# Half of one expert's down-projection load issued as eight transfers of eight partitions

## The chip, the cores and the metric

One Trainium2 chip, one core. The metric is device time in microseconds of one execution of the whole program; a version's time is the median of its runs. Lower is better. "Span" is the time from the first to the last instruction of the one execution that was profiled. TensorE (PE) multiplies matrices, ScalarE (ACT), VectorE (DVE) and GpSimd (POOL) do the rest, and SyncE (SP) issues nearly all transfers from HBM into the on-chip memory (SBUF, 128 partitions, here one big tensor named `arena`). Sixteen DMA engines carry out the transfers.

## The reference

Two blocks over 256 tokens of width 1024 in float32. The first has two layers of three attention branches. The second has a neighbourhood attention and a gated linear recurrence, and ends with a mixture of 16 experts in which each expert takes its 32 best tokens. The change lies in the experts:

```
xs = jax.vmap(lambda hb, ib: hb[ib])(h, idx)                     # 16 experts x 32 tokens x 1024
hid = (jax.nn.silu(jnp.einsum('becd,edf->becf', xs, w_gate))
       * jnp.einsum('becd,edf->becf', xs, w_up))                 # 16 x 32 x 2752
y = jnp.einsum('becf,efd->becd', hid, w_down) * gate[..., None]  # 16 x 32 x 1024
```

Each expert has three float32 matrices of 2752 x 1024 numbers, 11.3 MB each, 33.8 MB for one expert and 541 MB for all. Each is used for 32 tokens once.

## The kernel before

The program runs the two layers of the first block, the mixing part of the second and then the experts, one after the other, from about 1040 us on. All weights of the experts stream through a ring of `MRING = 7` slots in SBUF, each 128 partitions by 5504 floats. `MLOADS` is the list of the ring's loads in order. For each expert but the first it holds eight loads for gate and up, in pairs (`gate`, `up`) of 128 x 5504 floats (2752 KB), and then five loads for the down matrix, `(e, "down", 0)` to `(e, "down", 4)`. The first three of the five are one transfer of 128 x 4096 floats each (2048 KB, 16 KB in each partition; a partition holds four consecutive rows of the matrix, so a transfer reads one contiguous piece of HBM). The fourth is two transfers, the fifth three. `DOWN_PARTS` says so: `(1, 1, 1, 2, 3)`.

SP's loop over `MLOADS` (line 2406 on) first waits until the matmuls have used up the load that lay in the same slot seven loads ago, and then issues the load's transfers:

```
reader_of, count_of = USED[n - MRING]
used = {"rows": rows_used, "gate_up": gu_done, "down": dn_done}[reader_of]
sp.wait_ge(used.sem, used.at(0, count_of))
```

Every transfer adds 16 to the slot's semaphore when it has landed. `FULL[n]` is the count that the slot has when load n is complete, worked out by `slots_full` from `PARTS`, the number of transfers of each load. TensorE waits on it in `arrived`:

```
pe.wait_ge(moe_full[n % MRING], FULL[n])
```

TensorE's loop for an expert: gate and up products (lines 2547 and 2551) for eight pieces of the contraction, the scatter of the expert before it (L2498), transposes of the hidden values (L2516), the down products (L2579) for the five down loads, and a remainder (L2587, L2588). ACT and DVE do the gate function in between (L2598 to L2612, L2668 to L2682).

Two transfers of the program's earlier part are used below, because they are narrow: line 1219 writes a table to HBM from 12 partitions of `arena`, and line 1239 loads four pieces of 32 partitions each. Both are issued by GpSimd.

Of the kernel before, what the change touches and what calls it, by code (L numbers as in the profile page):

```python
# [14 lines left out]
P = 128  # L15
D = 1024
# [20 lines left out]
NE, CAP, FF = 16, 32, 2752  # L37
SLOT = 4 * 512
RING = 6
MRING = 7  # L40
# [424 lines left out]
def expert_loads():  # L465

    loads, used = [], []
    rows = 0
    for e in range(NE):
        for n in range(8):  # L470
            loads.append((e, "both", n) if e == 0 else (e, ("gate", "up")[n % 2], n // 2))
            done = n < 7 if e == 0 else n < 6
            if done and (e == 0 or n % 2 == 0):
                rows += 1
            used.append(("rows", rows) if done else ("gate_up", 3 * e + 3))
        for n in range(5):
            loads.append((e, "down", n))
            rows += n < 3
            used.append(("rows", rows) if n < 3 else ("down", e + 1))
    return loads, used  # L480


def slots_full(loads):

    total, full = [0] * MRING, []
    for n, (_, kind, i) in enumerate(loads):
        total[n % MRING] += 16 * PARTS(kind, i)
        full.append(total[n % MRING])
    return full


def PARTS(kind, i):

    if kind == "down":
        return DOWN_PARTS[i]
    return 2 if kind == "both" else 1


DOWN_PARTS = (1, 1, 1, 2, 3)
MLOADS, USED = expert_loads()  # L500
FULL = slots_full(MLOADS)
MLOAD_OF = {x: n for n, x in enumerate(MLOADS)}


def blocks_kernel(nc, A, out):
# [4 lines left out]
    with ExitStack() as ctx:  # L510
# [3 lines left out]
        def sem(name):  # L514
            return ctx.enter_context(nc.semaphore(name))
# [169 lines left out]
        def made(l, j):  # L685

            return (l + 1) * NJOB + j + 1
# [62 lines left out]
        @block.sync  # L750
        def _(sp):

            sp.sem_inc(job_done.sem, NJOB - PRE)
            for s_ in (*bank_read, misc_read, pt_done):
                sp.sem_inc(s_.sem, 1)

            for i in range(MOD_LOADS):
                if i >= RING:
                    sp.wait_ge(job_done.sem, made(0, FIRST_MODS.index(("ada", (i - RING) // 2)) - PRE))
                s_ = i % RING  # L760
                src = A["w_mods"][0, 512 * (i % 2):512 * (i % 2) + 512, 512 * (i // 2):512 * (i // 2) + 512]
                sp.dma_start(view(ring[:, s_, :], 4, 512), src.rearrange("(k p) c -> p k c", p=P)).then_inc(ring_full[s_], 16)
            for l in range(LAYERS):
                for i, (name, r, k, c0, w) in enumerate(LOADS):

                    if i - RING in GATE_LOADS:
                        half_read = gate_read if GATE_LOADS[i - RING] == 1 else gate_sum
                        sp.wait_ge(half_read.sem, half_read.at(l, 2))
                    elif i >= RING:
                        sp.wait_ge(job_done.sem, made(l, LAST_USER[i - RING]))  # L770
                    elif l > 0:
                        sp.wait_ge(job_done.sem, made(l - 1, LAST_USER[i - RING + NLOAD]))
                    else:
                        sp.wait_ge(job_done.sem, made(0, FIRST_MODS.index(("ada", (MOD_LOADS + i - RING) // 2)) - PRE))
                    s_ = (MOD_LOADS + i) % RING
                    sp.dma_start(view(ring[:, s_, 0:k * w], k, w), dram(name, l, r, k, c0, w)).then_inc(ring_full[s_], 16)
# [3 lines left out]
        def _(pe):  # L780
# [31 lines left out]
            for l in range(LAYERS):  # L812
# [3 lines left out]
                def slot(i):  # L816

                    if i not in waited:
                        waited.add(i)
                        pe.wait_ge(ring_full[(MOD_LOADS + i) % RING], 16 * (l * (NLOAD // RING) + (MOD_LOADS + i) // RING + 1))  # L820
                    _, _, k, _, w = LOADS[i]
                    return view(ring[:, (MOD_LOADS + i) % RING, 0:k * w], k, w)
# [847 lines left out]
        def _(pe):  # L1670
            waited = set()

            def slot(i):
                if i not in waited:
                    waited.add(i)
                    pe.wait_ge(ring_full[PLACE2[i][0]], 16 * (L2 * (NLOAD // RING) + PLACE2[i][1] + 1))
                _, _, k, _, w = LOADS2[i]
                return view(ring[:, PLACE2[i][0], 0:k * w], k, w)
# [708 lines left out]
        moe_full = [sem(f"expert_slot_full{i}") for i in range(MRING)]  # L2387
# [15 lines left out]
        @block.sync  # L2403
        def _(sp):

            for n, (e, kind, i) in enumerate(MLOADS):
                if n == 0:
                    sp.wait_ge(in2.sem, in2.at(0, 2 * HG_H))
                elif n == 3:
                    sp.wait_ge(hg2.sem, hg2.at(0, 2))  # L2410
                elif n == 4:
                    sp.wait_ge(job_done.sem, made(L2, JOB2["oT", 1]))
                elif n == 5:
                    sp.wait_ge(job_done.sem, made(L2, JOB2["wo2", 3]))
                elif n == 6:
                    sp.wait_ge(wsq.sem, wsq.at(0, 4))
                    sp.wait_ge(routed.sem, routed.at(0, 2))
                elif n >= MRING:
# [3 lines that stand above are left out]
                s_ = n % MRING  # L2422
                if kind == "down":
                    w_, slot = A["w_down_2"][0, e], mslot[s_]
                    if i < 4:
                        r0 = i // 2 * HALF + 4 * P * (i % 2)
                        sp.dma_start(slot[:, 0:4 * D], w_[r0:r0 + 4 * P, :].rearrange("(p k) c -> p (k c)", k=4)).then_inc(moe_full[s_], 16)
                    else:
                        for hf in range(2):
                            r0 = hf * HALF + 8 * P  # L2430
                            sp.dma_start(slot[:, 2 * D * hf:2 * D * hf + 2 * D],
                                         w_[r0:r0 + 2 * P, :].rearrange("(p k) c -> p (k c)", k=2)).then_inc(moe_full[s_], 16)
                    if i == 3:
                        sp.dma_start(slot[:, 4 * D:4 * D + 512],
                                     w_[FF - 64:FF, :].rearrange("r (h c) -> (r h) c", h=2)).then_inc(moe_full[s_], 16)
                    elif i == 4:
                        sp.dma_start(slot[:, 4 * D:5 * D], w_[LAST:HALF, :]).then_inc(moe_full[s_], 16)
                elif kind == "both":
                    for k, name in enumerate(("w_gate_2", "w_up_2")):
                        src = A[name][0, e, 2 * P * (i // 2):2 * P * (i // 2) + 2 * P, :].rearrange("(p k) c -> k p c", k=2)[i % 2]  # L2440
                        sp.dma_start(mslot[s_][:, FF * k:FF * k + FF], src).then_inc(moe_full[s_], 16)
                else:
                    src = A["w_gate_2" if kind == "gate" else "w_up_2"][0, e, 2 * P * i:2 * P * i + 2 * P, :]
                    sp.dma_start(mslot[s_], src.rearrange("(p k) c -> p (k c)", k=2)).then_inc(moe_full[s_], 16)

            for t in range(2):
                for c in range(2):
                    a = slice(512 * c, 512 * c + 512)
                    sp.wait_ge(fin_x.sem, fin_x.at(0, 2 * t + c + 1))
                    sp.dma_start(out[0, t * P:t * P + P, a], xv[:, t, a]).then_inc(out_done, 16)  # L2450
            sp.wait_ge(out_done, 64)
# [306 lines left out]
```

## Time and profile before

| | |
|---|---|
| median of 3 runs | 2347.01 us (2346.2 to 2348.6) |
| the profiled execution's own time | 2345.47 us |
| its span | 2343.7 us |
| granted TensorE clock, mean | 0.888 of full speed |
| TensorE matmul busy | 1808.4 us, 77% |
| DVE, ACT, POOL busy | 22%, 12%, 3% |
| HBM read | 709.02 MB |

The profiled execution is 1.5 us below the median of the three runs. In the profile, a busy share is that of the whole span; the page also has rows of 40 slices in tenths, of which each is 58.6 us. A wait is named by the line that waited and by what ended the wait. "To landing" is the time from the issue of a transfer to the last of its semaphore's increments, so it includes the time that the transfer stood behind others.

### The profile page before, as it was taken

The page shows a single profiled execution, that of the slowest core. Times are in us where ns is not written, and L with a number is a line of the kernel's source. Part 1 is how long each engine was busy: PE and PEld are TensorE (multiplying, and loading weights), DVE is VectorE, ACT ScalarE, POOL GpSimd, SP SyncE. Part 2 cuts the span into 40 slices and gives each one's busy share as a digit, 9 for nine tenths or more (in the row PEclk, how much of TensorE's full clock was granted, in tenths as well). Part 3 has the DMA queues.
Part 4 walks back from the last instruction along what each step waited for, and adds up shares of the span by engine and source line. Part 5 has one row for each costly group of instructions (what it writes and reads, how often), then busy time and mean ns, then how long its engine had stood idle before and what let it go on. Part 6 is the DMA issues. An engine that isn't in the chain of part 4 may idle for free.

```text
span 2343.7 us, 23974 instructions
## 1 busy us (share of the span) xinstructions
PE 1808.4 (77%) x10388; PEld 1018.3 (43%) x10388; DVE 524.9 (22%) x1136; ACT 287.4 (12%) x710; POOL 61.9 (3%) x101
## 2 busy tenths in 40 slices
PE   6999999999999999989666575656666665666666
PEld 3767785867786677554212121212221222222212
DVE  1234323234313337753000010000010000000001
ACT  1122211113220112311000000000000000000001
POOL 1000000000000300110000000000000000000000
PEclk9999999999999999999878787877787877788778
DMA  9664453443464341378999999999999999999996
GB/s 301 214 202 144 171 181 112 150 175 138 171 222 135 123 144 37 106 289 363 427 428 425 429 429 427 425 430 428 427 427 429 428 427 428 429 427 427 429 428 265
DMA packets 126223, 714.38 MB, mean 305 GB/s; under 512 B 11545, under 2 KB 16089, under 8 KB 96303
## 3 DMA queue, kind: packets, MB, share of 16 engines
q1 hardware_dynamic: 117568, 697.07, 73.4%
q10 hardware_dynamic: 6279, 9.88, 1.3%
q0 software_dynamic: 2272, 5.90, 1.1%
q8 instruction: 83, 1.36, 0.2%
q14 instruction: 21, 0.17, 0.0%
HBM read 709.02 MB, written 3.80 MB: 304 GB/s over the span
## 4 chain that ended last, share of the span: by engine, by line
PE 48%; DMA 46%; DVE 3%; SPq 1%; ACT 1%; issue 1%; POOL 0%; DVEq 0%; ACTq 0%
DMA arena<-in_w_up_dram 22%; DMA arena<-in_w_down_dram 20%; PE banks L830 14%; PE banks L2547 5%; PE banks L1723 4%; PE banks L918 4%; PE banks L1732 3%; PE banks L2579 2%; PE banks L926 2%; DMA arena<-in_w_mods_dram 2%; PE banks L2587 2%; PE banks L835 2%; DMA arena<-in_w_in_dram 1%; PE banks L946 1%; PE banks L1765 1%; PE banks L974 1%
## 5 line engine op out<-in xcount | busy, mean ns | idle before, releaser
L2547 PE MATMUL banks<-arena 128*32 128x512 f32 (+2 forms) x3072 | 418.1, 682 | 330.1 <-DMA arena<-in_w_up_dram 330.1
L2547 PEld LDWEIGHTS banks<-arena 128*32 128x32 f32 x3072 | 131.5, 132 | 587.1 <-issue 579.7
L830 PE MATMUL banks<-arena 128*128 128x256 f32 x1536 | 346.7, 382 | 7.6 <-DMA arena<-in_w_in_dram 7.6
L830 PEld LDWEIGHTS banks<-arena 128*128 128x128 f32 x1536 | 287.9, 191 | 50.3 <-DMA arena<-in_w_in_dram 8.8
L2579 PE MATMUL banks<-arena 128*32 128x512 f32 x1280 | 205.0, 792 | 95.2 <-DMA arena<-in_w_down_dram 95.2
L2675 DVE SCALAR_TENSOR_TENSOR arena<-arena,banks 64x512 f32<-64x512 f32 (+1 forms) x48 | 30.5, 635 | 517.9 <-ACT arena L2598 516.9
L2579 PEld LDWEIGHTS banks<-arena 128*32 128x32 f32 x1280 | 44.3, 132 | 229.9 <-DMA arena<-in_w_down_dram 129.7
L2598 ACT ACTIVATE arena<-banks 64x512 f32<-64x512 f32 (+1 forms) x48 | 26.6, 555 | 818.9 <-PE banks L2547 817.6
L1723 PE MATMUL banks<-arena 128*128 128x256 f32 x512 | 113.7, 380 | 1.4 <-DVE arena L2120 0.7
L1723 PEld LDWEIGHTS banks<-arena 128*128 128x128 f32 x512 | 95.9, 190 | 16.1 <-issue 3.8
L2682 DVE COPY arena<-banks 128x512 f32<-128x512 f32 x16 | 11.1, 692 | 350.1 <-PE banks L2588 350.1
L918 PE MATMUL banks<-arena 128*128 128x256 f32 x384 | 83.4, 379 | 1.7 <-DVE arena L1482 1.7
L918 PEld LDWEIGHTS banks<-arena 128*128 128x128 f32 x384 | 72.8, 190 | 12.3 <-issue 2.5
L1732 PE MATMUL banks<-arena 128*128 128x512 f32 x160 | 69.8, 593 | 0.0
L2668 DVE COPY arena<-banks 128x256 f32<-128x256 f32 x16 | 6.8, 425 | 258.4 <-PE banks L2485 258.4
L2498 PE MATMUL banks<-arena 128*128 128x512 f32 x128 | 60.0, 611 | 0.8 <-ACT arena L2612 0.8
L926 PE MATMUL banks<-arena 128*128 128x512 f32 x128 | 55.4, 593 | 3.5 <-DVE arena L1501 3.5
L2551 PE MATMUL banks<-arena 128*32 128x128 f32 x512 | 55.3, 295 | 0.0
L2516 PE MATMUL banks<-arena 64*128 64x64 f32 x176 | 30.1, 289 | 31.0 <-DVE arena L2677 31.0
L2612 ACT COPY arena<-banks 128x512 f32<-128x512 f32 x16 | 9.4, 585 | 327.9 <-PE banks L2588 327.9
L1129 ACT ACTIVATE arena<-arena 128x256 f32<-128x256 f32 x64 | 32.0, 500 | 118.1 <-DVE arena L1410 67.9
L2551 PEld LDWEIGHTS banks<-arena 128*32 128x32 f32 x512 | 34.4, 123 | 27.0 <-issue 8.9
(334 smaller groups left out, 1688.6 us busy)
## 6 DMA issues: line engine op xcount, KB each, us to landing
arena<-in_w_gate_dram SPq DMA_DIRECT2D x60, 2752.0 KB, 35.7
arena<-in_w_up_dram SPq DMA_DIRECT2D x60, 2752.0 KB, 32.7
arena<-in_w_down_dram SPq DMA_DIRECT2D x64, 2048.0 KB, 32.0
arena<-in_w_in_dram SPq DMA_DIRECT2D x68, 1024.0 KB, 7.7
arena<-in_w_mods_dram SPq DMA_DIRECT2D x48, 1024.0 KB, 7.3
arena<-in_w_down_dram SPq DMA_DIRECT2D x32, 1024.0 KB, 27.0
arena<-in_w_out_dram SPq DMA_DIRECT2D x12, 1024.0 KB, 5.7
arena<-in_w_gate_dram SPq DMA_DIRECT2D x8, 1376.0 KB, 9.6
```

The lines of the kernel that those rows point to most:

```text
L830: mm = pe.matmul(b[:, i * S:i * S + S], w, rhs[:, kt, :], start=kt == 0, stop=kt == 7)
L835: mm = pe.matmul(outp, cols(slot(i0 + kt // 4)[:, kt % 4, :]), rhs[:, kt, :], start=kt == 0, stop=kt == 7)
L918: mm = pe.matmul(b[:, i * S:i * S + S], w[:, k, c:c + P], zv[:, 4 * br + k, :], start=k == 0, stop=k == 3)
L926: mm = pe.matmul(b, hTv[:, kt, t * P:t * P + P], slot(loads[0] + kt // 4)[:, kt % 4, :], start=kt == 0, stop=kt == 7)
L1129: ins = nc.scalar.activation(Ev[:, u % 3, t * S:t * S + S], src, ACT.Exp, bias=nmx[:, u % 3, t:t + 1], scale=QK ** -0.5 if kind == "mla" e ...
L1723: mm = pe.matmul(b[:, i * S:i * S + S], slot(loads[kt // 4])[:, kt % 4, c0:c0 + P], rhs[:, kt, :], start=kt == 0, stop=kt == 7)
L1732: mm = pe.matmul(b, lhs[:, kt, (n % 2) * P:(n % 2) * P + P], slot(loads[kt // 4])[:, kt % 4, :], start=kt == 0, stop=kt == 7)
L2498: mm = pe.matmul(acc[2 * t + c], GT[:, e % 2, t * P:t * P + P], Y[:, 512 * c:512 * c + 512], start=e == 0, stop=e == NE - 1, skip_group_ch ...
L2547: mm = pe.matmul(bank[pc][32 * g:32 * g + 32, 0:w_], xsT[:, kt, CAP * e4:CAP * e4 + CAP], (wg if g < 2 else wu)[:, c:c + w_], start=kt == ...
L2551: mm = pe.matmul(bank[pc][32 * g:32 * g + 32, LAST - c0:w], xsT[:, kt, CAP * e4:CAP * e4 + CAP], (wg if g < 2 else wu)[:, FF - 64:FF].unsq ...
L2579: mm = pe.matmul(bank[c][32 * g:32 * g + 32, :], hTv3[:, j, 32 * hf:32 * hf + 32], w_[:, 512 * c:512 * c + 512], start=(g, c) not in start ...
L2587: pe.matmul(bank[c][0:32, :], hTv3[:, 10, 0:32], lo[:, 512 * c:512 * c + 512], start=False, stop=True)
```

## The change

For one load of one late expert, `(13, "down", 0)` (expert 13 of 0 to 15), the single transfer of 128 partitions is replaced by nine transfers: one of the partitions 0 to 63, and eight of eight partitions each for 64 to 127. Source, destination and bytes are the same. `PARTS` learns which load has nine transfers, so `FULL` of that load and of all later loads in its slot grows by 8 x 16.

```
+++ after.py
-    for n, (_, kind, i) in enumerate(loads):
-        total[n % MRING] += 16 * PARTS(kind, i)
+    for n, (e, kind, i) in enumerate(loads):
+        total[n % MRING] += 16 * PARTS(e, kind, i)
...
-def PARTS(kind, i):
+def PARTS(e, kind, i):
 
     if kind == "down":
-        return DOWN_PARTS[i]
+        return DOWN_PARTS[i] + (len(NARROW) - 1 if (e, i) == NARROW_AT else 0)
     return 2 if kind == "both" else 1
 
 
 DOWN_PARTS = (1, 1, 1, 2, 3)
+NARROW = [(0, 64)] + [(p, p + 8) for p in range(64, P, 8)]
+NARROW_AT = (NE - 3, 0)
...
                     if i < 4:
                         r0 = i // 2 * HALF + 4 * P * (i % 2)
-                        sp.dma_start(slot[:, 0:4 * D], w_[r0:r0 + 4 * P, :].rearrange("(p k) c -> p (k c)", k=4)).then_inc(moe_full[s_], 16)
+                        rows = w_[r0:r0 + 4 * P, :].rearrange("(p k) c -> p (k c)", k=4)
+                        for a, b in NARROW if (e, i) == NARROW_AT else [(0, P)]:
+                            sp.dma_start(slot[a:b, 0:4 * D], rows[a:b]).then_inc(moe_full[s_], 16)
```

What SP issues for expert 13, in the order of its program, before the change (the last `up` load and then the five down loads; the four transfers of 128 x 4096 are the loads 0 to 3):

```order
L2444 DMA arena<-in_w_up_dram 128x5504
L2427 DMA arena<-in_w_down_dram 128x4096 x4
L2434 DMA arena<-in_w_down_dram 128x512
L2431 DMA arena<-in_w_down_dram 128x2048 x2
L2437 DMA arena<-in_w_down_dram 128x1024
```

And the same place of the changed kernel, whose lines are numbered four higher:

```order
L2448 DMA arena<-in_w_up_dram 128x5504
L2431 DMA arena<-in_w_down_dram 64x4096
L2431 DMA arena<-in_w_down_dram 8x4096 x8
L2431 DMA arena<-in_w_down_dram 128x4096 x3
L2438 DMA arena<-in_w_down_dram 128x512
L2435 DMA arena<-in_w_down_dram 128x2048 x2
L2441 DMA arena<-in_w_down_dram 128x1024
```

One transfer has become one of 64 partitions and eight of 8; nothing else on SP moved, and the instructions of the other engines are the same.

## Rows read from the trace of the kernel before

**Rows 1.** The page: span; busy tenths and rates in 40 slices.
```profile
span 2343.7 us, 23974 instructions
...
PE   6999999999999999989666575656666665666666
...
DMA  9664453443464341378999999999999999999996
GB/s 301 214 202 144 171 181 112 150 175 138 171 222 135 123 144 37 106 289 363 427 428 425 429 429 427 425 430 428 427 427 429 428 427 428 429 427 427 429 428 265
```

**Rows 2.** Busy time by windows: each engine, TensorE's clock, DMA share, GB/s.
```profile
500.00:600.00 100.00, 98.27 (x502) 75.93 (x504) 41.42 (x117) 27.93 (x86) 0.70 (x1) 1.00 0.40 142
...
1200.00:1600.00 400.00, 247.29 (x1716) 87.33 (x1712) 29.98 (x53) 18.56 (x50) 0.00 (x0) 0.78 1.01 427
...
2110.00:2170.00 60.00, 37.15 (x283) 13.47 (x277) 4.76 (x8) 3.13 (x9) 0.00 (x0) 0.80 1.01 427
```

**Rows 3.** Waits of TensorE from 900 us on: total us, times, longest us.
```profile
PE banks L2547 <- DMA arena<-in_w_up_dram: 330.1, 60, 9.3
PE banks L2579 <- DMA arena<-in_w_down_dram: 95.2, 32, 4.3
PE banks L2516 <- DVE arena L2677: 31.0, 48, 0.8
```

**Rows 4.** Timeline of SP around the changed load: start us, us, what.
```profile
2110.85 0.33 SPq L2444 DMA_DIRECT2D arena<-in_w_up_dram  x1
2111.22 22.93 SPq L2427 DMA_DIRECT2D arena<-in_w_down_dram  x4
2134.19 0.43 SPq L2434 DMA_DIRECT2D arena<-in_w_down_dram  x1
```

**Rows 5.** The changed load's own transfer (line 2427, from 2111 to 2112 us).
```profile
L2427 SPq DMA_DIRECT2D arena<-in_w_down_dram x1: 432/432/432, 2111.2 to 2111.2; - x1
...
DMA to landing us min/median/max: 32.8/32.8/32.8
```

**Rows 6.** Timeline of TensorE for expert 13's down products and the next expert.
```profile
2150.85 7.06 PE L2579 MATMUL banks<-arena 128*32 128x512 f32 x48
2159.51 1.92 PE L2579 MATMUL banks<-arena 128*32 128x512 f32 x16 [1.60 <-DMA arena<-in_w_down_dram]
2165.73 3.54 PE L2579 MATMUL banks<-arena 128*32 128x512 f32 x16 [4.30 <-DMA arena<-in_w_down_dram]
...
2178.93 1.93 PE L2547 MATMUL banks<-arena 128*32 128x512 f32 x8 [7.95 <-DMA arena<-in_w_up_dram]
```

**Rows 7.** The end of the chain that ended last: start us, us, what.
```profile
2293.83 31.23 DMA arena<-in_w_down_dram
2325.06 0.04 issue
2325.10 2.77 PE banks L2579 x16
```

**Rows 8.** The page's DMA issues, three kinds: KB each, median us to landing.
```profile
arena<-in_w_out_dram SPq DMA_DIRECT2D x12, 1024.0 KB, 5.7
...
arena<-t_rows POOLq DMA_DIRECT2D x4, 576.0 KB, 9.1
...
t_rows<-arena POOLq DMA_DIRECT2D x1, 768.0 KB, 12.9
```

**Rows 9.** Line 1239: duration ns, first and last start us; least, median, longest landing.
```profile
L1239 POOL DMA_DIRECT2D arena<-t_rows x4: 617/621/694, 117.2 to 119.1; - x4
...
DMA to landing us min/median/max: 5.7/9.1/12.7
```

**Rows 10.** Timeline of SP from 110 to 135 us: all that it issued there.
```profile
126.45 6.89 SPq L776 DMA_DIRECT2D arena<-in_w_in_dram  x5
```

**Rows 11.** The page's DMA queues: packets, MB, share of 16 engines' span.
```profile
q1 hardware_dynamic: 117568, 697.07, 73.4%
...
q8 instruction: 83, 1.36, 0.2%
```

## The prediction, made before the changed kernel ran

> **What bounds the kernel now.** I read the page's rows of 40 slices first. Up to about 1050 us TensorE is busy nine tenths and the DMA engines about half. From slice 19 on the DMA row stands at 9 and the rate at 425 to 430 GB/s in every slice but the last, while TensorE is at 5 to 6 tenths [rows 1]. The windows say the same more sharply: 142 GB/s with TensorE busy 98.27 of 100 us in one window, 427 GB/s at a DMA share of 1.01 and TensorE busy 62% in the expert stage [rows 2]. So from about 1110 us on the kernel runs at the pace of its weight stream. The waits confirm it: TensorE waited 330.1 us for up weights, 95.2 us for down weights, and 31.0 us for DVE, the next kind [rows 3]. 427 GB/s over 16 engines is 26.7 GB/s for each engine.
>
> At the changed place the queue is deep. Expert 13's first down transfer is issued at 2111.22 us [rows 4] and lands 32.8 us later, at 2144.0 [rows 5]. Alone, its 2.10 MB would take 4.9 us at 427 GB/s; the rest is the line of earlier transfers. Its own reader starts at 2150.85 without a wait, so this load has 6.8 us to spare. But TensorE waits for transfers that stand behind it: 1.60 and 4.30 us for later down loads of the same expert and 7.95 us for the next expert's weights [rows 6]. Each engine of the sixteen always has a line of work, so time that is lost there is not won back by anything later. The chain that ended last has a transfer in it until 2325.06 us and 18 us of tail after it [rows 7]. A delay of the stream by x us is therefore x us of the kernel's time, with the 6.8 us of slack of no use, since it belongs to this one load alone.
>
> **The change part by part.**
>
> *Issue.* SP issues nine transfers instead of one. One of them costs 0.43 us of SP's time [rows 5], eight more are 3.5 us. SP was held from 2111.22 to 2134.19 over four such instructions, mostly waiting for slots [rows 4], and at least 25 us of transfers are in line. Behind the nine stand SP's next loads, whose issue is gated by slots that come free later. Cost 0; without that cover it would be 3.5 us.
>
> *The partitions 0 to 63.* One transfer of half the bytes. I know no row for 64 partitions beside a full stream. Taken at full rate its cost is 0; at the worst, if half the width means half the rate (below), 1.05 MB at 213 GB/s take 4.9 instead of 2.5 us, +2.5 us. I take 0, since over 16 engines each still has its share of the bytes to write, and keep the 2.5 us for the range.
>
> *The eight pieces.* Each is 8 x 16 KB = 131 KB. The trace of before has no transfer of 8 partitions, but two narrow kinds, both big enough to be read as a rate. Line 1239 loads four pieces of 32 partitions, 590 KB each [rows 8], with nothing of SP's between 110 and 126 us to disturb them [rows 10]. The first, issued at 117.2, landed after 5.7 us at 122.9; the last, issued at 119.1, landed after 12.7 us at 131.8 [rows 9] (I take the least landing for the first and the longest for the last). Three pieces in 8.9 us are 199 GB/s: less than half of 427, 6.2 GB/s per partition. Line 1219 reads 12 partitions, 786 KB, and needs 12.9 us [rows 8]. A wide 1.05 MB transfer needs 5.7 us [rows 8], of which 2.46 us is data at 427 GB/s and so some 3.2 us start and completion; leaving these off, 786 KB in 9.7 us are 81 GB/s, 6.8 GB/s per partition. So 32 and 12 partitions give nearly the same rate per partition, while 128 are held by the 26.7 GB/s of each engine. I carry this on to 8 partitions at 6.5 GB/s: 52 GB/s, 2.5 us for a piece, 20.2 us for eight one after the other. The same half takes 2.46 us now. **The sum: 20.2 - 2.5 = +17.7 us** on every engine that carries the pieces. The bounds: +21.1 - 2.5 = 18.6 at 6.2 GB/s, 19.3 - 2.5 = 16.8 at 6.8 GB/s; with the 2.5 us of the first half on top 21.1; and from below 0, when nothing is narrow about them (in a full queue the engines have other transfers to run, while they wait).
>
> The Trainium skill states a cause for such rates. By "SBUF — State Buffer", section "Door 1: The DMA port swizzle", four neighbouring partitions (with the four 32 further on) lie behind one of 16 ports of about 27 GB/s. By that rule a piece of eight neighbours goes through two ports, takes 2.4 us, and the eight together come to 16.9 us more than now (an estimate from that page). The rows on 32 and 12 partitions agree with it within a tenth; that a full stream runs beside the pieces, no row here shows.
>
> Why should the price not be hidden by the engines' other work? I assume that each engine takes its line in order; the queueing time of 32.8 us fits that. If a piece is shared out over eight engines, each of these has eight rows of 16 KB to write, one of each piece, into the same eight partitions as its seven neighbours at that moment; it can't pass to the next load before. The other eight engines run on, but a load is complete only when the last engine has delivered. So the slowest engines set the time, and they lose the 17.7 us once. Against the median of the runs, 2347.0 + 17.7 = **2364.7 us**; against the profiled execution 2345.5 + 17.7 = 2363.2, and the span goes from 2343.7 to 2361.4. I forecast in terms of the median.
>
> **The rivals.**
>
> *B, partly hidden, about 2355 us.* The pieces write different partitions one after the other. If the engines are not in step, one is at piece 3 while another is still at piece 2, and two pieces share 16 partitions' rate: 104 GB/s, 10.1 us for all, +7.6 us. A second thing acts the same way: the page has 83 instruction fetches that take 0.2% of 16 engines' span, 75 engine-us [rows 11]. Should they fall on some engines alone, say eight, these are up to 9.4 us behind the others, and if the pieces go to the other eight, a part of the loss falls into that lead: 17.7 - 9.4 = +8.3. For it: nothing holds the engines together in a deep queue. Against it: all share one rate, and a slow piece makes those behind it catch up. Together both could bring it down to +3; I put the case at 2350 to 2360 with 2355 as its middle.
>
> *C, no price of width, 2347 to 2349.5 us.* In a full queue the width might not count, because the pieces flow beside other transfers that use the rest of the partitions. Then what is left is on how many engines a piece is spread. On all 16 it is 0: 2347.0. On eight, the second half takes 1.05 MB at 8 x 26.7 = 213 GB/s, 4.9 instead of 2.5 us: +2.5, 2349.5. For it: a DMA share of 1.01 leaves each engine's time as the one thing that is short. Against it: the 199 GB/s of 32 partitions, where also nothing else was short. The Trainium skill ("DMA: Bandwidth & Descriptors", section "Why a DMA increments its semaphore by 16 and not by 1") says that a transfer runs on the largest number of engines up to 16 that divides its outermost size, and on the lowest-numbered. By this rule it is eight engines, and the same ones for each of the eight pieces; no row shows which engines a transfer used.
>
> *D, faster, 2344.5 us.* If the instruction fetches burden the very engines that the pieces do not use, and width costs nothing, the late engines get 2.5 us less to carry, and the early ones have room for 2.5 more: 2347.0 - 2.5. For it: rows 11, if fetches are uneven. It decides only where the fetch-burdened engines are more than 2.5 us behind and rival C's view of width holds. It stays inside 0.2%.
>
> *E, dearer than the sum, about 2371 us.* The engines that do not carry the pieces also write into these partitions, for their own later loads, and take a share of their rate. With five writers where I counted four, a piece takes 2.5 x 5/4 = 3.15 us, eight 25.2 us: +22.7, 2369.7, and up to 2.5 us for the first half.
>
> **How the numbers follow.** 0.2% is 4.7 us, about what a measurement of this kernel can tell from no change; so the border to slower is 2351.7 us. Chances: the forecast (2359 to 2368) 0.37; B 0.25, of which a fifth lies under the border; C 0.25; D 0.06; E 0.07. Slower is 0.37 + 0.20 + 0.07, 0.64. The same is 0.05 + 0.25 and most of D, 0.33. Faster by over 4.7 us needs more relief than D can give: 0.03. The range from 2347 to 2369 leaves out most of E, D and that part of C in which the runs scatter downwards (the runs before scatter by 2.4 us), about 0.19.
>
> **What would show it.** In the changed kernel's profile, the GB/s row should dip in the slice around 2140 to 2170 us: 7.6 MB (17.7 us at 427 GB/s) are missing if all engines wait, about half of that if eight run on. TensorE's waits for down weights should grow by most of 17 us, near 2145 to 2170 us, at the down products of expert 13 or at the first products of expert 14; before 2140 us nothing should differ. After that each expert should take as long as before, and the tail after the last landing should be 18 us as before. SP's nine issues should show 0.43 us each and no wait of TensorE that ends with them. If the pieces' landing is within 3 us of what 32.8 us would give, width costs nothing and C holds. If the delay at expert 13 is there but smaller at the end, an uneven load on the engines took part of it. The prediction is wrong, above all, if the price per partition does not carry over from 32 and 12 partitions in an empty queue to 8 in a full one.

## The result

The changed kernel took 2364.97 us (median of 6 runs, 2362.81 to 2366.7), the kernel before 2346.86 (6 runs, 2345.35 to 2348.95): +18.1 us, ratio 1.0074 with a 95% interval of 1.0064 to 1.0084. Slower, and within 0.3 us of the forecast. The experiments show that this was partly luck: one of the two terms of the sum was wrong by 7.6 us, and what the parts cost together made up for it.

The page of the changed kernel, span and slices, beside [rows 1]:

```profile
span 2364.6 us, 23982 instructions
...
DMA  9664453443464341388999999999999999999996
GB/s 303 208 200 143 163 183 113 153 175 140 160 226 144 105 143 36 109 309 363 428 427 426 428 428 428 427 428 427 428 426 429 427 427 426 429 427 325 429 427 258
```

One slice of the expert stage, the 37th, fell to 325 GB/s; the others of that stage are within 7 GB/s of before, the last included. The DMA row doesn't show it: it stays at 9. Windows of 10 us tell more (busy time of each engine, clock, DMA share, GB/s):

```profile
2120.00:2130.00 10.00, 3.94 (x52) 1.81 (x42) 0.00 (x0) 0.00 (x0) 0.00 (x0) 0.88 1.00 427
2130.00:2140.00 10.00, 7.79 (x56) 2.94 (x56) 0.00 (x0) 0.00 (x0) 0.00 (x0) 0.61 1.02 354
2140.00:2150.00 10.00, 0.00 (x0) 0.00 (x0) 0.00 (x0) 0.00 (x0) 0.00 (x0) 0.74 1.04 207
2150.00:2160.00 10.00, 5.65 (x41) 2.03 (x45) 0.00 (x0) 0.18 (x1) 0.00 (x0) 0.58 0.98 209
2160.00:2170.00 10.00, 6.31 (x47) 2.58 (x39) 3.85 (x6) 2.95 (x9) 0.00 (x0) 0.76 0.98 336
2170.00:2180.00 10.00, 6.02 (x36) 1.01 (x32) 0.00 (x0) 0.00 (x0) 0.00 (x0) 0.73 1.01 420
```

For 20 us the stream ran at half its rate, with all DMA engines busy. In the last five windows 6.1 MB are missing against 427 GB/s, 14.3 us' worth. Where TensorE felt it, from the timeline of the changed kernel and, for the same instruction group, of the kernel before (start us, us, and in brackets the idle time before it):

```profile
2154.35 4.54 PE L2551 MATMUL banks<-arena 128*32 128x512 f32 x24 [14.46 <-DMA arena<-in_w_up_dram]
```
```profile
2139.31 2.74 PE L2547 MATMUL banks<-arena 128*32 128x512 f32 x9 [5.57 <-DMA arena<-in_w_up_dram]
```

These are the last gate and up weights of expert 13. They stand ahead of the changed load in the line, and the wait for them was 8.9 us longer. What was narrow has slowed what was wide and in front of it. That is the observation from which the theory below comes.

The totals of the waits, beside [rows 3], hide the loss:

```profile
PE banks L2551 <- DMA arena<-in_w_up_dram: 333.7, 60, 14.5
PE banks L2583 <- DMA arena<-in_w_down_dram: 97.2, 34, 4.4
```

Together 5.6 us more than before, where the span has 20.9 more. TensorE's busy time is up by 16 us (1824.5 against 1808.4 on the page) at a mean granted clock of 0.882 instead of 0.888; idle time plus busy time is fixed by the span, and matmuls that take longer eat the idle time. The longest single wait, 14.5 instead of 9.3 us, is the row that tells.

The profiles also differ before the change. In the profiled execution of the changed kernel SP issued the first expert load (the first of these rows) 5.7 us later than in that of before (the second):

```profile
1046.72 0.34 SPq L2445 DMA_DIRECT2D arena<-in_w_gate_dram  x1
```
```profile
1041.00 0.34 SPq L2441 DMA_DIRECT2D arena<-in_w_gate_dram  x1
```

The twelve kernels below have this issue between 1040.60 and 1047.51 us, with no relation to their edit. So for one profile I also give the **stage time**, from this issue to the last landing (the end of the last transfer in the chain). Before: 2325.06 [rows 7] - 1041.00 = 1284.1. The changed kernel's chain has

```profile
2316.04 29.95 DMA arena<-in_w_down_dram
2345.99 0.04 issue
```

and so 2345.99 - 1046.72 = 1299.3, +15.2 us. It is one execution of each, free of what happens before the experts; how far it scatters by itself was not measured.

### The profile page after: what moved, and what is told of

It is laid out like the page before. It is cut to its first block, busy times and chain, and to the rows that moved or that the text cites. A ratio compares the mean times of both kernels' runs of the same rounds, so it can differ in the third digit from the quotient of the medians.

```text
span 2364.6 us, 23982 instructions
## 1 busy us (share of the span) xinstructions
PE 1824.5 (77%) x10388; PEld 1024.3 (43%) x10388; DVE 525.0 (22%) x1136; ACT 287.7 (12%) x710; POOL 61.9 (3%) x101
## 4 chain that ended last, share of the span: by engine, by line
PE 48%; DMA 46%; DVE 3%; SPq 1%; ACT 1%; issue 1%; POOL 0%; DVEq 0%; ACTq 0%
DMA arena<-in_w_up_dram 22%; DMA arena<-in_w_down_dram 21%; PE banks L832 14%; PE banks L2551 5%; PE banks L1725 4%; PE banks L920 4%; PE banks L1734 3%; PE banks L928 2%; PE banks L2583 2%; DMA arena<-in_w_mods_dram 2%; PE banks L837 1%; PE banks L2591 1%; DMA arena<-in_w_in_dram 1%; PE banks L948 1%; PE banks L1767 1%; PE banks L976 1%
## 5 line engine op out<-in xcount | busy, mean ns | idle before, releaser
L2551 PE MATMUL banks<-arena 128*32 128x512 f32 (+2 forms) x3072 | 425.0, 691 | 333.7 <-DMA arena<-in_w_up_dram 333.7
L2602 ACT ACTIVATE arena<-banks 64x512 f32<-64x512 f32 (+1 forms) x48 | 26.7, 556 | 830.0 <-PE banks L2551 828.7
L2555 PEld LDWEIGHTS banks<-arena 128*32 128x32 f32 x512 | 34.7, 124 | 28.0 <-issue 10.1
```

The costliest lines, as they stand in the source:

```text
L2551: mm = pe.matmul(bank[pc][32 * g:32 * g + 32, 0:w_], xsT[:, kt, CAP * e4:CAP * e4 + CAP], (wg if g < 2 else wu)[:, c:c + w_], start=kt == ...
L2555: mm = pe.matmul(bank[pc][32 * g:32 * g + 32, LAST - c0:w], xsT[:, kt, CAP * e4:CAP * e4 + CAP], (wg if g < 2 else wu)[:, FF - 64:FF].unsq ...
```

## The experiments

All were run beside the kernel before, and the medians' differences are against its median of the same series (2346.98 for e1 to e4, 2347.41 for e5 to e8, 2347.64 for e9 to e12).

| | place, pieces | median, difference | ratio (95%) | stage time, difference |
|---|---|---|---|---|
| changed kernel | 13: 64 + 8 x 8 | +18.1 | 1.0074 (1.0064 to 1.0084) | +15.2 |
| e1_columns | 13: nine of 128 partitions | +1.2 | 1.0007 (0.9997 to 1.0017) | +0.7 |
| e2_two_halves | 13: 64 + 64 | +14.1 | 1.0056 (1.0040 to 1.0073) | +14.6 |
| e3_strided | 13: 64 + 8 x 8, four apart | +15.5 | 1.0067 (1.0051 to 1.0084) | +15.0 |
| e4_all_eights | 13: 16 x 8 | +20.3 | 1.0082 (1.0067 to 1.0097) | +17.3 |
| e5_early_eights | 2: 64 + 8 x 8 | +16.6 | 1.0065 (1.0048 to 1.0082) | +17.7 |
| e6_early_halves | 2: 64 + 64 | +5.4 | 1.0020 (1.0011 to 1.0030) | +6.9 |
| e7_only_low | 13: 64, rest left out | +5.1 | 1.0024 (1.0015 to 1.0034) | +6.0 |
| e8_only_eights | 13: 8 x 8, rest left out | +12.0 | 1.0046 (1.0031 to 1.0061) | +14.7 |
| e9_early_strided | 2: 64 + 8 x 8, four apart | +11.0 | 1.0040 (1.0029 to 1.0052) | +9.3 |
| e10_early_all_strided | 2: 16 x 8, four apart | +11.9 | 1.0047 (1.0032 to 1.0062) | +10.5 |
| e11_early_all_eights | 2: 16 x 8 | +15.5 | 1.0065 (1.0048 to 1.0082) | +18.6 |
| e12_early_sixteens | 2: 64 + 4 x 16 | +7.9 | 1.0037 (1.0022 to 1.0051) | +9.2 |

An interval here is 4.5 to 8 us wide, so neighbours in the table often can't be told apart.

**e1_columns: the same number of transfers and bytes, none narrow.**

```
-NARROW = [(0, 64)] + [(p, p + 8) for p in range(64, P, 8)]
+NARROW = [(0, 2 * D)] + [(c, c + D // 4) for c in range(2 * D, 4 * D, D // 4)]
...
+                            sp.dma_start(slot[:, a:b], rows[:, a:b]).then_inc(moe_full[s_], 16)
```

> The same load again as nine transfers, and the second half of its bytes again as eight pieces of 128 KB, but cut along the free dimension: one transfer of 128 partitions x 2048 floats and eight of 128 partitions x 256 floats. Theory W (width: the pieces are slow because few partitions take them): no price of width is left, 0 to +1 us against the kernel before, the 1 for rows of 1 KB. Theory T (each extra transfer in the stream costs a fixed time, 18.1 / 8 = 2.3 us): +18 us as in the changed kernel. Theory C (only the number of engines): 0.

+1.2 us, with an interval from -0.7 to +4.0. Eight more transfers cost nothing that is clear of the noise, and Theory T (+18) falls; the price is in the partitions. The stream does have a small dip here too, 360 GB/s at a DMA share of 0.89 from 2130 to 2140 us and 1.1 MB missing in 30 us, so a small price isn't excluded.

**e2_two_halves: the upper half left whole.**

```
-NARROW = [(0, 64)] + [(p, p + 8) for p in range(64, P, 8)]
+NARROW = [(0, 64), (64, P)]
```

> The load as two transfers of 64 partitions each, so the first of the nine is kept and the eight pieces are one. Theory W by rate per partition (64 partitions at 6.2 to 6.8 GB/s are 400 to 435 GB/s, that is full rate): 0. Theory P, a form of W (what counts is not the number of partitions but how many groups of four neighbours at a distance of 8 x 4 are written at once, and 64 neighbouring partitions have no more such groups than 32): each half at half rate, 2 x 2.5 = +4.9 us, a little less if the rest of the stream covers it. Theory T: +2.3 us. Theory C: 0, since 64 divides over 16 engines.

+14.1 us: none of the theories. Two transfers of 64 partitions, each half of the load, cost over three quarters of what the changed kernel lost, and three times what half a rate for 2.1 MB would be. Its windows:

```profile
2130.00:2140.00 10.00, 5.43 (x51) 2.19 (x41) 0.00 (x0) 0.00 (x0) 0.00 (x0) 0.84 1.07 272
2140.00:2150.00 10.00, 0.00 (x0) 0.00 (x0) 0.00 (x0) 0.00 (x0) 0.00 (x0) 0.50 0.97 183
2150.00:2160.00 10.00, 7.65 (x64) 3.50 (x64) 3.68 (x6) 2.26 (x5) 0.00 (x0) 0.83 0.98 215
```

**e3_strided: the eight partitions of a piece four apart.**

```
+NARROW = [(0, 64, 1)] + [(a + j, a + 32, 4) for a in (64, 96) for j in range(4)]
...
+                            sp.dma_start(slot[a:b:st, 0:4 * D], rows[a:b:st]).then_inc(moe_full[s_], 16)
```

> As in the changed kernel, nine transfers and eight pieces of eight partitions, but the eight partitions of a piece are four apart (64, 68, ..., 92, then 65, 69, ... and the same from 96 on) and no longer neighbours. Theory W by the number of partitions alone: +18 us as in the changed kernel. Theory P (neighbours share a way in): the eight engines of a piece write into eight groups, each shared with one other engine at most; a row of 16 KB takes twice 0.61 us, eight rows 9.8 us instead of 2.5 to 4.9, so about +5 to +10 us. Theory T: +18 us. Theory C: +2.5 us.

+15.5, outside P's 5 to 10, between the two halves and the changed kernel, and not to be told from either. At this place most of the price is there as soon as a transfer has 64 partitions or fewer, so the test is blunt here, and it is repeated at expert 2 below.

**e4_all_eights: the lower half in eights too.**

```
+NARROW = [(p, p + 8) for p in range(0, P, 8)]
```

> The whole load in sixteen pieces of eight neighbouring partitions. Theory W and T: twice the price of the changed kernel, +36 us. Theory P with other writers counted (the engines that do not carry the pieces write into the upper 64 partitions and are in the way there only): the first eight pieces are cheaper than the last eight, in all +24 to +30 us. Theory C: +4.9 us.

+20.3: twice the pieces, only 2 us more. A price per piece or per narrow byte is out (W and T, 36 us), and P as I had it is missed too.

**The lag.** After these four I looked for what lasts 28 us in e2. The views show no single DMA engine, but the trace records each of a transfer's 16 semaphore increments and every row that an engine writes. I grouped the increments of wide gate and up loads that had landed before the narrow load was reached. For such loads the times of the 16 increments after the first, in ns, are:

```
e2, expert 13: 0 103 206 628 842 1022 1231 1642 | 6494 6551 6600 6691 6851 7956 8022 8737
e6, expert 2:  0 105 142 211 223 254 319 352 605 694 1209 1561 1585 1941 1959 2017
```

Late in the stream the 16 increments have split into eight that lead and eight that come 6 to 7 us later; early, all are within 2 us. I take each increment for one engine.

The split is there without any narrow load. In the kernel before, the increments of a wide load stand 2.0 us apart at 1140 us, 2.5 at expert 2, 8.5 at expert 13 and 10.1 at the end, the leading eight always within 2.3 us of each other. The rise goes in steps, and the steps have a companion: between 1130 and 2310 us I compared the 120 gate and up loads each with the next. The sum of the 16 times rose by more than 1 us 37 times, and in 35 of these cases an instruction fetch (16 KB, about 1.07 us, the kind of [rows 11]) started between the two loads' late increments; of the other 82 cases 80 had none, and the sum stayed within 0.7 us. I read from it that the fetches put eight engines behind, about 1.75 us of summed lag for each.

In the changed kernel the last wide load ahead of the narrow one, the `up` load issued at 2116.72 us, shows the two groups parted:

```
before,  issued 2110.85, us after issue: first 19.82, eighth 22.05 | ninth 26.33, last 28.33
changed, issued 2116.72, us after issue: first 19.59, eighth 23.73 | ninth 33.28, last 37.50
```

The first six increments are within 0.5 us of those before; the late group's come 7 to 9 us later. And the durations of single rows (16 KB rows belong to down loads, 22 KB rows to wide gate and up loads) are:

```
before, 2110 to 2170 us: 16 KB median  615 ns; 22 KB median  820 ns
e2,     2134 to 2144 us: 16 KB median 1206 ns; 22 KB median 1607 ns
e5,     1270 to 1288 us: 16 KB median 1856 ns
e9,     1268 to 1282 us: 16 KB median 1226 ns
e11,    1270 to 1288 us: 16 KB median 1434 ns
```

In e2 rows of the narrow load and rows of wide loads took twice as long at the same time. (e5, e9 and e11 come below.) That gave **theory L**: while some engines work on the narrow load, they also halve the rate of those that are still at a wide one; with the engines 8.7 us apart this happens twice, first as the leaders pass through the narrow load and then as the others do. e5 and e6 repeat the edits at expert 2.

**e5_early_eights and e6_early_halves: the change, and e2, at expert 2.**

```
-NARROW_AT = (NE - 3, 0)
+NARROW_AT = (2, 0)
```

> The changed kernel's nine transfers, but for expert 2 instead of expert 13. By now the two 64-wide halves alone cost 14 us at expert 13, far more than 4.9 us. Theory L (lag): while an engine works on a narrow transfer, it also slows the wide transfer that another engine is still at; late in the stream the 16 engines stand up to 8 us apart, so that first one group's narrow part slows all, and then the other's. At expert 2 they stand about 2 us apart and meet the narrow part together: +6 to +11 us instead of +18. Theory W (a fixed price of the pieces themselves, wherever they stand): +18 us again, since nothing later wins time back.

> The two 64-wide halves, but for expert 2. Theory L: close to twice 2.5 us, +5 to +8 us. A fixed price of two 64-wide transfers: +14 us as at expert 13.

The halves: +5.4 instead of +14.1, intervals well apart, and close to the 4.9 us of half rate for 2.1 MB. The eights: +16.6, where L expected at most 11. The windows of e5 and then of e6 show the difference:

```profile
1260.00:1270.00 10.00, 3.07 (x32) 0.99 (x24) 0.00 (x0) 0.00 (x0) 0.00 (x0) 0.84 1.04 339
1270.00:1280.00 10.00, 7.24 (x60) 2.89 (x60) 2.69 (x4) 2.04 (x4) 0.00 (x0) 0.76 1.08 151
1280.00:1290.00 10.00, 1.27 (x7) 0.97 (x7) 1.16 (x3) 1.09 (x5) 0.00 (x0) 0.58 0.95 147
```
```profile
1260.00:1270.00 10.00, 2.47 (x12) 0.68 (x16) 0.00 (x0) 0.00 (x0) 0.00 (x0) 0.61 1.04 295
1270.00:1280.00 10.00, 8.07 (x71) 4.14 (x67) 3.85 (x6) 3.13 (x9) 0.00 (x0) 0.84 0.97 274
1280.00:1290.00 10.00, 5.64 (x40) 0.86 (x32) 0.00 (x0) 0.00 (x0) 0.00 (x0) 0.87 0.99 421
```

Eights hold the whole stream down to 147 GB/s, a third, for 20 us; halves to about two thirds for less. So the eights do have a price of their own, and L alone is not enough. Where the engines are together, as I read it, this price is seen clean; at expert 13 the lag has put another one over it.

**e7_only_low and e8_only_eights: one part of the change alone.** Both leave out the other half of the load.

```
e7: +NARROW = [(0, 64)]
e8: +NARROW = [(p, p + 8) for p in range(64, P, 8)]
```

> Leaves work out: of the load (13, down, 0) only the partitions 0 to 63 are loaded, as one transfer, and the other 64 keep what an earlier load left there. 1.05 MB less are 2.5 us less at 427 GB/s. The prediction's view (a 64-wide transfer costs nothing extra): -2.5 us. Theory L (half of the two halves' price each): 14 / 2 - 2.5 = +4.5 us.

> Leaves work out: of the load (13, down, 0) only the partitions 64 to 127 are loaded, in the eight pieces, and the other 64 keep what an earlier load left there. The prediction's view (the eight pieces carry the whole price): 17.7 - 2.5 = +15 us. Theory L (the first 64-wide transfer has about 7 of the 18 us): 18 - 7 - 2.5 = +8.5 us.

+5.1 and +12.0. With the 2.5 us of bytes that each leaves out, the first transfer of 64 partitions costs 7.6 us and the eight pieces 14.5. Together 22.1, so the parts would overlap by some 4 us in the changed kernel. This is rough: by the stage times the two are 8.5 and 17.2, against 15.2 for both together. That the first transfer has a price of several us is clear of the noise; how much of the rest is the pieces' own and how much overlaps is not.

**e9 to e12, at expert 2: which partitions, how many, how wide.** e9 is e3's list and e12 has `[(0, 64)] + [(p, p + 16) for p in range(64, P, 16)]`; e11 is e4's list; e10 is

```
+NARROW = [(a + j, a + 32, 4) for a in (0, 32, 64, 96) for j in range(4)]
```

> At expert 2, where the engines meet the narrow load almost together: one transfer of partitions 0 to 63, then eight pieces of eight partitions that are four apart. Theory W (a rate per partition, whichever they are): +16.6 us as for pieces of eight neighbours at the same place. Theory P (neighbours share a way in, in groups of four with the four 32 further on; a row then takes as many times 0.61 us as engines write into its group): each group has two writers, the piece's and the one of the running wide load, eight rows x 1.22 = 9.8 us for the pieces and 2.4 for the first half, less 4.9 now: +7 to +10 us.

> At expert 2, the whole load in sixteen pieces of eight partitions that are four apart, on both halves. Theory W: twice the price per partition, +33 us. Theory P: sixteen rows for each of eight engines, eight of them (lower half) at most shared with each other, eight shared with the engines of the upper half: +8 to +12 us, hardly more than e9 although twice as many pieces.

> At expert 2, the whole load in sixteen pieces of eight neighbours. Theory W: +33 us. Theory P: four engines of a piece write into one group. Lower half: four writers, 8 rows x 2.4 us = 20; upper half: these and one engine of the running load, more; pieces that are not in step bring it down: +18 to +32 us, and clearly more than e10 with its sixteen pieces of the same size.

> At expert 2, the upper half in four pieces of sixteen neighbours instead of eight of eight. Theory W: 16 partitions at 6.5 GB/s are 104 GB/s, 2.5 us a piece, four of them 10 us instead of 2.5, and 2.5 for the first half: +10 us. Theory P: on 16 engines a row each, four engines in a group as before but half as many rows for each: +5 to +8 us. Theory T (a price per piece, 2.3 us): +9 us.

e9: +11.0 (stage time +9.3) where the same pieces of neighbours in e5 gave +16.6 (+17.7). Same number of transfers, of partitions in each, and of bytes; only which eight partitions go together differs. The intervals of the two ratios overlap by 1 us, but the slowest of seven runs of e9 (2359.97) is faster than the fastest of four of e5 (2362.75), the stage times are 8 us apart, rows took 1226 instead of 1856 ns, and the windows of e9 have no 147:

```profile
1270.00:1280.00 10.00, 8.47 (x64) 3.69 (x56) 3.57 (x6) 2.15 (x5) 0.00 (x0) 0.76 1.01 215
1280.00:1290.00 10.00, 6.70 (x35) 1.56 (x35) 0.28 (x1) 0.99 (x5) 0.00 (x0) 0.58 0.99 387
```

P's range for e9, 7 to 10, holds by the stage time and is missed by 1 us by the median. e10: sixteen such pieces, +11.9 (+10.5), hardly more than eight. Theory W's +33 is out, P's 8 to 12 holds. e11, sixteen pieces of neighbours: +15.5 (+18.6), again far from 33. P wanted 18 or more; the stage time is there, the median is not. That it lies above e10 holds for the stage time (8 us); of the medians the intervals overlap. P counted four writers and 2.4 us for a row of e11, and the rows took 1.43 us; nor did sixteen pieces of neighbours cost more than the eight of e5. So P has the direction for neighbours, but not the size. e12: +7.9 (+9.2) fits W and T, and lies at P's upper edge; it decides nothing.

## Why the prediction came out

*The kernel is held by its weight stream, and a loss in it is not won back.* Right. The tail after the last landing is 18.6 us in both profiles (2343.7 - 2325.06 and 2364.6 - 2345.99), the rate is back at 420 and 436 GB/s right after the dip, and at expert 2, over 1000 us before the end, the loss was still there (e5, e6). The 6.8 us of slack of the changed load were of no use. (One reading of the rows is off by a slice: the 19th has 363 GB/s and a DMA digit of 8 [rows 1], and the full stream starts with the 20th. Nothing in the sum rests on it.)

*Issue at no cost.* Right: the first nine issues took 3.48 us of SP's time,

```profile
2117.09 3.48 SPq L2431 DMA_DIRECT2D arena<-in_w_down_dram  x9
```

and e1, with as many, lost 1.2 us (-0.7 to +4.0) for issue and short rows together.

*The partitions 0 to 63: 0, at worst 2.5 us.* **This term was wrong.** Alone it costs 7.6 us (e7), three times my worst case. I had priced the transfer's own bytes at half rate and left out that it slows other transfers, among them those ahead of it in the line.

*The eight pieces: 17.7 us (16.8 to 18.6).* Alone they cost 14.5 us by the median of e8 and 17.2 by its stage time, so this term was near, and 3.2 us too large at most by these two. In the medians the errors, +7.6 and -3.2, and the overlap of -4 of the parts add up to nothing: the first term's error was cancelled by things that the sum didn't have, which is luck. That a rate per partition carries over from 32 and 12 partitions was the reasoning behind the number, and that rule is refuted: by it e10 and e11 would have cost 33 us, and they cost 11.9 and 15.5. What the narrow rows of the trace before showed was, as I read them now, not a rate per partition but the sharing of groups. For those two kinds, made of neighbours, both give nearly the same number.

*What takes its place.* Theory P: four neighbouring partitions, with the four that lie 32 further on, have one way in, and rows that go into one such group at the same time share its 26.7 GB/s. For it: neighbours or not, at the same place and count (e5 against e9), and sixteen spread pieces at hardly more than eight (e9, e10). The Trainium skill states these groups, as 16 ports of about 27 GB/s each, in "SBUF — State Buffer", section "Door 1: The DMA port swizzle". The runs agree for halves and spread pieces, where two writers to a group make 16 KB rows last 1206 and 1226 ns, twice the 615. For pieces of neighbours they agree in direction alone: P's four writers would be 2460 ns, and the medians are 1856 (e5) and 1434 (e11). In the prediction I used this section only as a price of the piece. The same section of the Trainium skill says that 64 partitions have no more ports than 32, and that should have told me that two of 16 engines share a way in already at 64 partitions.

Neighbours in SBUF are neighbours in HBM too in all these edits, so one may ask whether the reading side is the narrow one. The wide transfers of the trace before speak against it. In that kernel each transfer of line 2431 reads 1 MB in one piece, as much as a half does, in rows of 8 KB, and the one of line 2434 reads 256 KB in one piece in rows of 2 KB. Between 2130 and 2200 us their rows took 313 and 84 ns (medians), 26.2 and 24.4 GB/s for an engine, where the rows of e2 had 13.6. No kernel here changed the partitions and left the reads as they were, so for the pieces of 128 KB this stays an inference.

*Rival B (engines out of step make it cheaper).* Its premise holds: in the kernel before the engines were 8.5 us apart at this place, and the steps of the lag say that the fetches put them there. But no gain came of it. For halves it was dearer where the lag was large: 14.1 at 8.7 us of lag, 5.4 at 2.0. The lag is the difference that I can see between the two places; I found no edit that changes it alone, so this cause is argued from two places, from row durations and from the late group of the `up` load, not isolated. For eights the place makes no clear difference (18.1 and 16.6).

*Rivals C and D (no price of width)* are out by every run that has narrow pieces. *Rival E* was right that the engines of the running wide loads pay too, which its 2369.7 overdid.

*What would show it.* The dip is where I said, but for its start: the window from 2130 us is in it already, where I had said that nothing would differ before 2140. The wide loads ahead of the narrow one are part of it. Its 6.1 MB lie between my 7.6 for "all wait" and half of that. The wait I named at expert 13 or 14 came earlier, at weights ahead of the changed load, and the totals of the waits did not grow by 17 us. The landing went as forecast, and not as rival C needs it (within 3 us of 32.8): the changed load's reader had no wait before and now had one,

```profile
2166.81 3.64 PE L2583 MATMUL banks<-arena 128*32 128x512 f32 x16 [1.75 <-DMA arena<-in_w_down_dram]
```

so the load had landed 49.7 us after its first issue at 2117.09, not after 32.8.

What stays open: no record here names the engine of a fetch, so that the fetches fall on the same eight engines is inferred from the steps of the lag. The lag as the cause of the higher price of halves was not isolated. What a row costs when pieces of neighbours are in flight was measured and is not explained. And how much of the 18.1 us is from the runs and not from the edit is open, since the stage time has only 15.2.

## What to carry to other kernels

In a stream that is held by DMA, as this one, cut a load along the free dimension (nine transfers of 128 partitions cost +1.2 us) and not along the partitions: even two halves cost 5.4 and 14.1 us for a 2 MB load, more than the 4.9 us that the load itself takes. If narrow pieces can't be avoided, partitions four apart were cheaper at expert 2 (e9, +11.0 against +16.6); at expert 13 no difference was clear (e3). A narrow transfer's price is paid by its neighbours in the queue too, those ahead of it included, so count the time in which anything narrow is in flight, not its bytes. And a forecast that hits can be wrong in its terms: run the parts alone before believing the sum.

## What was not expected

Two transfers of 64 partitions cost 14.1 us late and 5.4 us early in the same stream. A DMA share of 1.0 says nothing on the rate: it was 0.95 at 147, 1.04 at 207 and 1.00 at 427 GB/s. The 16 DMA engines drift apart over this long stream, from some 2 us at expert 2 to 8.7 us at expert 13, in two groups of eight, in steps that fall on the instruction fetches.
